# Doubling the last key tile with VectorE copies, and reordering the work around the last gate and recurrence

**Profiler page.** One profiled execution on the slowest core, in us unless ns is written; L12 is line 12 of the kernel. 1 busy time (PEld: TensorE's weight loads), 2 busy tenths in 40 slices (PEclk: granted clock), 3 DMA queues, 4 the chain that ended last, 5 costly groups with the idle time before them and its releaser, 6 DMA issues. The chain is left out here.

```text
span 468.1 us, 5776 instructions; the slowest of 8 cores (461.7 to 468.1 us)
## 1 busy us (share of the span) xinstructions
PE 448.0 (96%) x2154; PEld 364.8 (78%) x2154; DVE 347.6 (74%) x406; ACT 299.6 (64%) x368; POOL 40.9 (9%) x101
## 2 busy tenths in 40 slices
PE   1999999999999999999999999999999999998995
PEld 0889988788888878887888888887888888874563
DVE  3892797888699767968679665967679665883795
ACT  4971497854966895549846684629664865584821
POOL 3114010111000010001000100001000100000000
PEclk9989999999999999999999989999999989999998
DMA  7942066455112851149301551159110640397721
GB/s 210 315 128 90 1 168 204 144 144 132 46 46 62 251 146 45 48 116 298 85 15 35 138 141 42 48 169 274 57 47 6 207 110 0 120 261 251 275 85 45
DMA packets 17771, 58.59 MB, mean 125 GB/s; under 512 B 2672, under 2 KB 2800, under 8 KB 17744
## 3 DMA queue, kind: packets, MB, share of 16 engines
q1 hardware_dynamic: 14912, 51.98, 36.1%
q0 software_dynamic: 2688, 6.16, 5.1%
q10 hardware_dynamic: 144, 0.09, 0.2%
HBM read 53.37 MB, written 0.72 MB: 116 GB/s over the span
## 5 line engine op out<-in xcount | busy, mean ns | idle before, releaser
L818 DVE TENSOR_TENSOR w_lo<-w_lo_f,w_hi 128x1024 fp32r<-128x1024 f32 (+2 forms) x68 | 80.5, 1204 | 18.8 <-ACT w_hi L462 18.7
L462 ACT ACTIVATE w_hi<-w_lo_f 128x1024 fp32r<-128x1024 f32 (+2 forms) x68 | 69.5, 1042 | 11.8 <-DMA w_lo_f<-in_slabs 6.2
L1301 PE MATMUL ps_b<-h_hi,w_hi 128*128 128x512 f32 x224 | 72.6, 406 | 0.0
L1301 PE MATMUL ps_b<-h_hi,w_lo 128*128 128x512 f32 x224 | 71.1, 399 | 0.0
L1301 PE MATMUL ps_b<-h_lo,w_hi 128*128 128x512 f32 x224 | 70.7, 398 | 0.0
L1301 PE MATMUL ps_a<-h_hi,w_hi 128*128 128x512 f32 x128 | 41.4, 406 | 9.9 <-ACT h_hi L520 9.9
L1301 PEld LDWEIGHTS ps_b<-h_hi,w_lo 128*128 128x128 f32 x224 | 43.4, 194 | 9.3
L1301 PEld LDWEIGHTS ps_b<-h_lo,w_hi 128*128 128x128 f32 x224 | 43.3, 193 | 9.4
L1301 PEld LDWEIGHTS ps_b<-h_hi,w_hi 128*128 128x128 f32 x224 | 41.7, 194 | 7.9 <-DVE w_lo L865 0.4
L1301 PE MATMUL ps_a<-h_lo,w_hi 128*128 128x512 f32 x128 | 40.7, 400 | 0.0
L1301 PE MATMUL ps_a<-h_hi,w_lo 128*128 128x512 f32 x128 | 40.6, 399 | 0.0
(11 more groups left out here) (233 smaller groups left out, 873.5 us busy)
## 6 DMA issues: line engine op xcount, KB each, us to landing
w_lo_f<-in_slabs SPq DMA_DIRECT2D x76, 512.0 KB, 5.9
k_hi<-k_hi POOLq DMA_DIRECT2D x16, 256.0 KB, 7.3
h_lo_f<-in_slabs SPq DMA_DIRECT2D x4, 1024.0 KB, 9.9
h_lo_f<-in_xt SPq DMA_DIRECT2D x7, 512.0 KB, 11.3
w_lo_f<-in_slabs SPq DMA_DIRECT2D x4, 256.0 KB, 8.3
merge<-in_b_merge POOLq DMA_DIRECT2D x2, 512.0 KB, 6.4
w_lo_f<-in_slabs SPq DMA_DIRECT2D x2, 408.0 KB, 15.1
h_lo_f<-in_xt SPq DMA_DIRECT2D x2, 256.0 KB, 7.8
```

The source lines that it names most:

```text
L462: nc.scalar.activation(w_hi[:, s % RING_HI, 0:width(m)], w_lo_f[:, m % RING_LO, 0:width(m)], ACT.Copy).then_inc(s_whi, 1)
L818: nc.vector.tensor_tensor(w_lo[:, m % RING_LO, 0:width(m)], w_lo_f[:, m % RING_LO, 0:width(m)], w_hi[:, s % RING_HI, 0:width(m)].bitcast(f ...
L1301: last = mm(dst[:, b * BANK:(b + 1) * BANK], w[:, cols], h[:, kt, b * BANK:(b + 1) * BANK], start=(kt == 0 and p == 0), stop=(kt == KT - 1 ...
```

**Timings so far.**

- time, median of 3 runs (lowest to highest): 473.52 us (472.08 to 475.14)
- the profiled execution: its own time / span of its slowest core: 469.97 us / 468.1 us
- spans of the eight cores: 461.7 to 468.1 us
- granted TensorE clock of the cores: 0.979 to 0.993
- TensorE busy: 448.0 us (96% of the span)
- VectorE / ScalarE busy: 347.6 us (74%) / 299.6 us (64%)

**Task.**

```python
h = rms_norm(x, pre_norm_w)
q, k, v, f_logit, gate_a, x_r, gate_r, mg_a, mg_r = split_columns(h @ w_in + b_in)
# 16 heads of 64; two heads make one tile of 128 channels
s = q @ k.T * scale + c_t - c_s            # c = cumsum(log_sigmoid(f_logit)), causal mask
y_a = (softmax(s) @ v * silu(gate_a)) @ w_branch_a
xc = causal_depthwise_conv(x_r)
r, i = sigmoid(xc @ rg_wa + rg_ba), sigmoid(xc @ rg_wx + rg_bx)
a = exp(-8 * r * softplus(-lam))
h_t = a_t * h_(t-1) + sqrt(1 - a_t**2) * (i_t * xc_t)
y_r = (h * silu(gate_r)) @ w_branch_r
m = sigmoid(mg_a) * y_a + sigmoid(mg_r) * y_r
x = x + rms_norm(m @ w_out, post_norm_w)
```

**Change tried.** The two transfers that copy the halves of `k_hi` are left out for the last tile, and VectorE copies them behind `keys_lo(7)`. Slab 3 of `W_branch_r` is split by VectorE ahead of `keys_scaled(7)`, and slab 4 by ScalarE ahead of `probs_hi(13)`. TensorE does three slabs, not two, ahead of the last gate, and two behind it. ScalarE does the recurrence's exponential ahead of `exp_row(14)` and its square root right behind it. VectorE does `recurrence_input(7)` ahead of `pv_sum(14)`.

```diff
--- before.py
+++ after.py
@@ -245,7 +245,7 @@
             "scores", "neg_max", "exp_done", "row_sum_inv", "row_sum_turned"))
         s_pt, s_phi, s_plo, s_pv, s_half, s_osum, s_o, s_ua = (sem(n) for n in (
             "probs_turned", "p_hi", "p_lo", "pv_full", "pv_half", "pv_summed", "o_step", "ua_ready"))
-        s_k_half = sem("last_keys_half")
+        s_k_half, s_klast = sem("last_keys_half"), sem("last_keys_doubled")
         s_kept, s_uhi, s_ulo = sem("first_state_kept"), sem("ur_hi"), sem("ur_lo")
         s_yr, s_wa_half, s_m, s_mt, s_mhi, s_mlo = (sem(n) for n in (
             "yr_gated", "wa_first_half", "m_step", "m_turned", "m_hi", "m_lo"))
@@ -441,8 +441,8 @@
                 for i in range(1, CT):
                     pool.wait_ge(s_s, 2 * i)
                     forget_rows(i)
-                    keys_other_half(i)
                     if i < CT - 1:
+                        keys_other_half(i)
                         gate_weights(i + 1)
             @block.scalar
             def _(act):
@@ -756,6 +756,7 @@
                 exp_row(2 * i - 1)
                 hi_until(LAST["wr", 3])
                 pv_half(2 * i - 2)
+                hi_until(LAST["wr", 4])
                 probs_hi(2 * i - 1)
                 gate_weights_hi(i)
                 conv_hi(i)
@@ -767,11 +768,11 @@
                 hi_until(LAST["wr", 4])
                 gate_i_sigmoid(i)
                 decay_tanh(i)
+                decay_exp(i)
                 exp_row(HEADS - 2)
-                decay_exp(i)
+                decay_root(i)
                 probs_hi(HEADS - 2)
                 exp_row(HEADS - 1)
-                decay_root(i)
                 pv_half(HEADS - 2)
                 probs_hi(HEADS - 1)
                 w_out_hi(0)
@@ -938,6 +939,13 @@
                         dve.wait_ge(s_khi, 2 * i + h + 1)
                         nc.vector.scalar_tensor_tensor(k_lo[rows, h, :], kk[rows, :], par("k", i, rows), k_hi[rows, h, :].bitcast(f32),
                                                        ALU.add, ALU.subtract).then_inc(s_klo, 1)
+
+                def last_keys_other_half():
+
+                    for h in range(2):
+                        rows, to = slice(h * HD, (h + 1) * HD), slice((1 - h) * HD, (2 - h) * HD)
+                        dve.wait_ge(s_khi, 2 * CT - 1 + h)
+                        nc.vector.tensor_copy(k_hi[to, h, :], k_hi[rows, h, :]).then_inc(s_klast, 1)
 
                 def gated_input(i):
 
@@ -1194,10 +1202,11 @@
                 probs_lo(b)
                 gate_weights_lo(i)
                 conv_lo(i)
+                lo_until(LAST["wr", 3])
                 keys_scaled(i)
                 ur_low()
                 keys_lo(i)
-                lo_until(LAST["wr", 3])
+                last_keys_other_half()
                 pv_sum(b)
                 pair_scaled(i - 1)
                 lo_until(LAST["wr", 4])
@@ -1206,10 +1215,10 @@
                 row_max(HEADS - 2)
                 row_max(HEADS - 1)
                 probs_lo(HEADS - 2)
+                recurrence_input(i)
                 pv_sum(HEADS - 2)
                 row_sums_inv(i)
                 probs_lo(HEADS - 1)
-                recurrence_input(i)
                 recurrence_scan(i)
                 states_gated(i)
                 pv_sum(HEADS - 1)
@@ -1353,7 +1362,7 @@
                 def scores(u):
                     i, h = divmod(u, 2)
                     if h == 0:
-                        pe.wait_ge(s_kdup, 32 * (i + 1))
+                        pe.wait_ge(*((s_klast, 2) if i == CT - 1 else (s_kdup, 32 * (i + 1))))
                         pe.wait_ge(s_klo, 2 * i + 2)
                         pe.wait_ge(s_crow, 32 * (i + 1))
                         pe.wait_ge(s_qone, 2 * i + 2)
@@ -1558,9 +1567,9 @@
 
                 a, b = HEADS - 2, HEADS - 1
                 pe.wait_ge(s_kk, CT)
-                branch_r(0, 2)
+                branch_r(0, 3)
                 gates(CT - 1, 1)
-                branch_r(2, 5)
+                branch_r(3, 5)
                 scores(a)
                 branch_r(5, 7)
                 turn_probs(a)
```

**Forecast.** TensorE was taken to bound the stretch after 412 us; 1.5 + 0.9 - 0.7 - 0.3 + 0.6 = 2.0 us less gave a forecast of 471.5 us, range 469.3 to 474.0.

**After the run.** The kernel needs nearly the same time, 0.39% less.

The changed kernel took 471.13 us (median of 19 runs, 469.27 to 473.59) against 473.18 us (19 runs) before: a ratio of 0.9961, with a 95% interval of 0.9947 to 0.9974, or 1.9 us less (1.2 to 2.5). A second comparison on another chip gave 0.9946 (0.9929 to 0.9962), or 2.6 us less (1.8 to 3.4).

The account below looks back on a forecast made before the run.

Parts of the forecast that it names:

- The three waits go, 3.0 us together: TensorE after 412 us: idle 1.5 us before head 14's scores, 0.9 before the last gate, 0.6 before the last W_branch_r slab.
- the key wait: TensorE before the scores of head 14: copies ending near 418.0 us, well before 423.66, remove 1.5 us.
- the gate wait: TensorE before the last gate: a third W_branch_r slab ahead of it covers 0.9 us.
- The copies were taken at 1.3 us each: VectorE behind keys_lo: two 64x1024 copies at 1.3 us each, from 415.41 us to near 418.0.
- TensorE would wait 0.7 us for slab 4 of W_branch_r: Copies push slab 4's splitting to about 419.0 to 420.2 us; TensorE, there near 419.4, waits some 0.7 us.
- The square root between two softmax exponentials: ScalarE: 3.6 us of table loads and root before head 15's exponential; 0.3 us new wait before head 14's value product.
- The earlier recurrence removes the last 0.6 us: TensorE before the last W_branch_r slab: the scan is done earlier, so the 0.6 us wait for the gated states goes.
- The sum, 3.0 us of waits less 1.0 us of new ones: TensorE's last stretch: 1.5 + 0.9 - 0.7 - 0.3 + 0.6 = 2.0 us gained; merge and W_out only move forward.
- The way to the slower side: Probabilities of heads 14 and 15 late, TensorE waits some 4 us, time about 475.5 us; slower by over 1%: chance 0.04.

**Why the prediction came out, and which of its sizes were off.**

**The cause.** The kernel became 1.9 us faster (ratio 0.9961, interval 0.9947 to 0.9974; 0.9946, interval 0.9929 to 0.9962, in a second comparison) because TensorE no longer stands still at three places of its last 55 us: 1.5 us for the transferred keys, 0.9 us for ScalarE's sigmoid of the last gate, 0.6 us for the gated states. From the first product of the last tile's first gate to the last W_out product (the stretch) it takes 47.1 us where the granted clock stays at 1.00, against 49.3 to 50.9 us by core before. By single edits, each read on eight cores: the third slab ahead of the gate gives 1.1 us (48.2 us with two slabs), the earlier recurrence 0.8 us (47.9 us with its order put back), and the copies 0.2 to 1.8 us by core (49.1 us with the copies alone in the kernel before). These parts are shown by the stretch; the whole times of these kernels are too close together to tell them apart.

**The three waits go, 3.0 us together** was forecast: right. None of them is left, and no wait of that size replaced them. Their worth was a little more than the profile's idle time: 3.7 us of stretch on the core where the waits were 3.0 us. The prediction took the key wait and the gate wait as two separate gains; they are one chain, as told below, and their sum holds only because both were removed.

**The copies were taken at 1.3 us each, from another operation of the same shape:** wrong, 0.7 us each. From this followed the forecast that TensorE would wait 0.7 us for slab 4 of W_branch_r, whose splitting stands behind the copies on VectorE. There was no such wait, as slab 4 was ready 0.4 us early. With copies written in a form that takes 1.2 us each, a wait of 0.6 to 0.7 us appeared on all eight cores. The Trainium skill's page "VectorE: DVE Perf Modes", section "Mode 2×_2P — use both read ports for one tensor", says that an operation with one source and its output in SBUF can do two elements per cycle even in fp32, and one with two tensor sources cannot; by that rule the trace agrees, with 0.70 us for the copy and 1.24 us for the two-source form of 64x1024.

**The square root between two softmax exponentials was to cost TensorE 0.3 us:** wrong, it cost nothing. The 3.6 us of two table loads and the root are in the trace, but the exponential of head 15 was ready 0.1 us before the value product that waits for it began. The products by two slabs of W_branch_r and two of W_branch_a cover all of it, with no more to spare.

**The earlier recurrence removes the last 0.6 us, the wait for the gated states:** right, with 0.8 us in the stretch.

**The sum, 3.0 us of waits less 1.0 us of new ones, and the time, 471.5 us** against 471.13. The new waits of 1.0 us that the sum subtracts did not come, so on the core it was worked out for the stretch gained 3.7 us. That 2.0 us lies so near the measured 1.9 is in part luck: it subtracted two waits that never came, and it took every core's gain to be that of one. The 1.5 us for the keys was read on one core alone and was 0 to 1.5 us by core; at a clock of 1.00 the stretch gained 2.2 to 3.8 us by core. Which core sets the end, and why one comparison shows 1.9 us and the other 2.6, was not settled; their intervals overlap. One traced execution of the changed kernel had a longer stretch on four cores, by 0.4 to 0.5 us at a granted clock of 0.81 for about seven microseconds; how often that happens in either kernel is not known.

**The way to the slower side** was that the probabilities of heads 14 and 15 come later and cost TensorE about 4 us. Nothing of that showed. A danger that the prediction did not name lay elsewhere: the changed kernel with the two transfers put back in place of the copies, and so with three slabs of W_branch_r ahead of the gate, had a ratio of 0.9993 (0.9981 to 1.0006) to before, as good as no change. TensorE then reached the scores earlier and waited for the keys for up to 2.8 us, and on the three cores with waits of 2.5 us and more its granted clock fell, to a mean of 0.57 to 0.72 over four microseconds.

**What to carry to other kernels.**

When several waits of the bounding engine stand before the same product, they are not separate gains: filling the first one only moves the time to the next, until what ends last is earlier too. Here filling the gate's wait made the wait for the keys 0.9 to 2.8 us instead of 0 to 1.5. Take the duration of an instruction that is to be added from the same operation with the same number of sources, not merely from the same shape. Look at every core before counting a wait on a transfer, since it may be 1.5 us on one and nothing on another.

**What the runs showed of the hardware.**

- A wait of TensorE can have a second price. In the changed kernel with the transfers put back, behind 2.5 to 2.8 us of waiting for a transfer, on three cores, the stretch was 51.5 to 51.7 us, against 48.8 to 49.0 us behind waits of 1.4 to 1.6 us on four. The granted clock of all three fell to 0.50, its lower level of 1.2 GHz, for a little over three microseconds; a product of 128x512 took 0.63 us there, against 0.39. Behind the shorter waits it stayed at 1.00. This is one execution, and no run changed the length of the wait alone. The Trainium skill's page "TensorE: Matmul & The Clock Gate", section "What's actually happening", describes a gate that lets half the pulses through when the engine has been idle; the trace agrees, in that 0.50 is the 1.2 GHz level and came within 1.3 us behind the longest waits.
- A VectorE copy of 64x1024 from one half of the partitions to the other, with an fp32r output, took 0.70 us; the same values by a two-source operation took 1.24 us.
- A switch of ScalarE's table cost 1.31 us in the trace, 1.28 of it the load itself: the instruction before it ended at 417.79 us and the one behind it began at 419.10.
- The mean granted clock of an execution does not tell the clock of a part of it. In the second traced execution of the changed kernel, a core with a mean of 0.93 lost it all in its first 180 us (0.81 to 0.87), and the stretch took 47.05 us on a core at a mean of 0.93, as on one at 1.00. In the first one, four cores with a mean of 0.96 were granted 0.81 for about seven microseconds inside the stretch, with no wait of TensorE before it, and took 47.5 to 47.6 us.
